# Second attention of a two-block kernel: values with tokens on partitions, head norm by row sums

### Which function is being tuned?

```python
def diff_attend(q, k, v, lam):
    s = jnp.einsum('bqhid,bkhid->bhiqk', q, k) * ATTN_SCALE
    p = jax.nn.softmax(s, axis=-1)
    a = p[:, :, 0] - lam * p[:, :, 1]
    return jnp.einsum('bhqk,bkhe->bqhe', a, v)          # 8 heads, 256 queries, 512 keys, 128 values

def merge_branches(heads, f, ga, gf, subln_g, lam_init, w_ao, w_fo, w_o):
    attn = (rmsnorm(heads, subln_g) * (1.0 - lam_init)).reshape(b, n, V_W)   # norm over each head's 128 values
    fg = f.reshape(b, n, F_GROUPS, F_GROUP_DIM)
    four = jnp.fft.fftn(fg, axes=(1, 3), norm='ortho').real.reshape(b, n, F_W)
    y = jax.nn.sigmoid(ga) * (attn @ w_ao) + jax.nn.sigmoid(gf) * (four @ w_fo)
    return y @ w_o
# then x + g1 * that, a norm, a router, and 16 experts over the chosen tokens
```

### What does the change do?

The attention weights become the stationary operand of the value product and the values the moving one, so each head comes out with 128 tokens on partitions, in two tiles, and its channels along the row. ScalarE squares each head right after it is kept, and the same instruction adds up each row, into 16 columns of `small`. One square root and one reciprocal of 128x16 give the spread; VectorE multiplies the heads by it in four pairs. TensorE then turns the scaled heads back by 16 transposes, and the gain `small[:, 44:45]` is applied where ScalarE and VectorE evict and split them. The product with ones is gone. The first Fourier step takes token tile 1 first, and its waits are split by tile; ScalarE's and VectorE's work behind the loop is put in another order, with ScalarE's square root table fetched ahead of the last head's copy. The squares themselves are written to `c_pad`, which GpSimd zeroes again afterwards. The number of rounds gets a semaphore of its own.

```diff
-                         ("route_max", 1), ("chosen", 1), ("route_diff", 1), ("tables", 10), ("rounds", 1)],
+                         ("route_max", 1), ("chosen", 1), ("route_diff", 1), ("tables", 10)],
...
-        heads = A(2, 2048).rearrange("p (h n) -> p h n", h=8)
-        heads_sq, heads_rms = hall[:, 0], hall[:, 1]
+        heads = A(2, 2048).rearrange("p (t h n) -> p t h n", t=TT, h=8)
+        heads_ss, heads_rms = small[:, 0:16], small[:, 52:68]
+        heads_lo, head_sq = hall_r[:, 0], c_pad[:, :, :].rearrange("p (t a) n -> p t (a n)", t=TT)
...
+            pool.wait_ge(*W("heads_sq", 16))
+            pool.memset(c_pad[:, :, :], 0.0).then_inc(S("w_zero"), 1)
...
-                for k in range(4):
-                    m = mm(ps[:, 1, 0:T], v_all[:, k, h * P:(h + 1) * P], att_t[h % 2][:, k, :], start=k == 0,
-                           stop=k == 3)
+                for t in range(TT):
+                    for k in range(4):
+                        m = mm(ps[:, 1, t * P:(t + 1) * P], att_t[h % 2][:, k, t * P:(t + 1) * P],
+                               v_all[:, k, h * P:(h + 1) * P], start=k == 0, stop=k == 3)
                 m.then_inc(S("att_o"), 1)
...
-            pe.wait_ge(*W("w2_copied", 22))
+            pe.wait_ge(*W("w2_copied", 14))
             pe.wait_ge(*W("att_t", 16))
-            pe.wait_ge(*W("heads_kept", 8))
-            for t in range(TT):
+            for t in (1, 0):
+                if t == 0:
+                    pe.wait_ge(*W("w2_copied", 22))
+                    pe.wait_ge(*W("heads_kept", 8))
                 for g in range(4):
                     m = mm(ps[:, 2 * t + g // 2, (g % 2) * T:(g % 2 + 1) * T], f_t[:, g, t * P:(t + 1) * P],
                            C("dft_d"))
                     if g % 2:
                         m.then_inc(S("dft_1"), 1)
+
+            def turn_heads(j):
+
+                pe.wait_ge(*W("heads_scaled", j + 1))
+                for h in range(2 * j, 2 * j + 2):
+                    for t in range(TT):
+                        m = pe.transpose(ps[:, 4 + j, (h % 2) * T + t * P:(h % 2) * T + (t + 1) * P],
+                                         heads[:, t, h, :], ident)
+                m.then_inc(S("heads_turned"), 1)
+
             pe.wait_ge(*W("att_p", 32))
-            pe.wait_ge(*W("heads_sq", 2))
-            for h in range(8):
-                m = mm(ps[:, 4 + h // 2, (h % 2) * T:(h % 2 + 1) * T], ones, heads_sq[:, h, :])
-                if h % 2:
-                    m.then_inc(S("heads_ss"), 1)
+            turn_heads(0)
+            turn_heads(1)
...
+            turn_heads(2)
+            turn_heads(3)
...
-                            pe.wait_ge(*W("heads_lo", k // 4 + 1))
+                            pe.wait_ge(*W("heads_lo", k // 2 + 1))
...
             def keep_head(h):
                 act.wait_ge(*W("att_o", h + 1))
-                f(heads[:, h, :], ps[:, 1, 0:T], ACT.Copy).then_inc(S("heads_kept"), 1)
-
-            def square_heads(first, last):
-                act.wait_ge(*W("heads_kept", last))
-                f(heads_sq[:, first:last, :], heads[:, first:last, :], ACT.Square).then_inc(S("heads_sq"), 1)
+                f(heads[:, :, h, :], ps[:, 1, 0:T].rearrange("p (t n) -> p t n", t=TT), ACT.Copy).then_inc(
+                    S("heads_kept"), 1)
+
+            def square_head(h):
+                act.wait_ge(*W("heads_kept", h + 1))
+                for t in range(TT):
+                    f(head_sq[:, t, :], heads[:, t, h, :], ACT.Square,
+                      accum_out=heads_ss[:, 8 * t + h:8 * t + h + 1]).then_inc(S("heads_sq"), 1)
...
+                if h:
+                    square_head(h - 1)
             keep_product(21)
-            square_heads(0, 7)
+            fetch(ACT.Sqrt)
             keep_head(7)
-            square_heads(7, 8)
-
+            square_head(7)
+            act.wait_ge(*W("heads_sq", 16))
+            f(heads_rms, heads_ss, ACT.Sqrt, scale=1.0 / P, bias=EPS_COL).then_inc(S("heads_root"), 1)
+
+            act.wait_ge(*W("att_turned", 16))
+            for t in (1, 0):
+                for g in range(2):
+                    act.wait_ge(*W("dft_1", 2 * (1 - t) + g + 1))
+                    f(dft_mid[:, t, 2 * g:2 * g + 2, :], halves(2 * t + g), ACT.Copy).then_inc(S("dft_mid"), 1)
+
+            def heads_high(j):
+                act.wait_ge(*W("heads_turned", j + 1))
+                f(heads_hi[:, 2 * j:2 * j + 2, :], halves(4 + j), ACT.Copy, scale=small[:, 44:45]).then_inc(
+                    S("heads_hi"), 1)
+
+            act.wait_ge(*W("head_gain", 1))
             split(N_FO)
-            act.wait_ge(*W("att_turned", 16))
-            for t in range(TT):
-                for g in range(2):
-                    act.wait_ge(*W("dft_1", 2 * t + g + 1))
-                    f(dft_mid[:, t, 2 * g:2 * g + 2, :], halves(2 * t + g), ACT.Copy).then_inc(S("dft_mid"), 1)
-            for j in range(4):
-                act.wait_ge(*W("heads_ss", j + 1))
-                f(heads_rms[:, 2 * j:2 * j + 2, :], halves(4 + j), ACT.Sqrt, scale=1.0 / P,
-                  bias=EPS_COL).then_inc(S("heads_root"), 1)
+            heads_high(0)
+            heads_high(1)
+            act.wait_ge(*W("att_a", 16))
+            split(N_FO + 1)
             for g in range(2):
                 act.wait_ge(*W("dft_2", g + 1))
                 if g == 0:
@@ -1698,17 +1726,13 @@
                 f(four_t[:, 2 * g:2 * g + 2, :], halves(g), ACT.Copy).then_inc(S("four_t"), 1)
                 act.wait_ge(*W("four_t", g + 1))
                 f(four_hi[:, 2 * g:2 * g + 2, :], four_t[:, 2 * g:2 * g + 2, :], ACT.Copy).then_inc(S("four_hi"), 1)
-            act.wait_ge(*W("att_a", 16))
-            split(N_FO + 1)
+            heads_high(2)
+            heads_high(3)
+            split(N_AO)
             for m in (gf, ga):
                 f(m, m, ACT.Sigmoid).then_inc(S("gates_sig"), 1)
-            for n in range(N_AO, N_O2):
+            for n in range(N_AO + 1, N_O2):
                 split(n)
-                if n == N_AO:
-                    for j in range(2):
-                        s4 = slice(4 * j, 4 * j + 4)
-                        act.wait_ge(*W("heads_normed", j + 1))
-                        f(heads_hi[:, s4, :], heads[:, s4, :], ACT.Copy).then_inc(S("heads_hi"), 1)
...
-            split(N_FO)
-
-            def invert(j):
-                v.wait_ge(*W("heads_root", j + 1))
-                hr = heads_rms[:, 2 * j:2 * j + 2, :]
-                v.reciprocal(hr, hr).then_inc(S("heads_inv"), 1)
-
             def four_rest(g):
                 v.wait_ge(*W("four_hi", g + 1))
                 tt(four_lo[:, 2 * g:2 * g + 2, :], four_t[:, 2 * g:2 * g + 2, :], four_hi[:, 2 * g:2 * g + 2, :],
                    ALU.subtract).then_inc(S("four_lo"), 1)
 
-            invert(0)
-            invert(1)
+            def heads_low(j):
+                v.wait_ge(*W("heads_hi", j + 1))
+                stt(heads_lo[:, 2 * j:2 * j + 2, :], ps[:, 4 + j, :].rearrange("p (f n) -> p f n", f=2), small[:, 44:45],
+                    heads_hi[:, 2 * j:2 * j + 2, :], ALU.mult, ALU.subtract).then_inc(S("heads_lo"), 1)
+
+            v.wait_ge(*W("heads_root", 1))
+            link(v.reciprocal(heads_rms, heads_rms))
+            by_head = heads_rms.rearrange("p (t h) -> p t h", t=TT)
+            for j in range(4):
+                pair = heads[:, :, 2 * j:2 * j + 2, :]
+                tt(pair, pair, by_head[:, :, 2 * j:2 * j + 2].unsqueeze(3).broadcast_to([P, TT, 2, P]),
+                   ALU.mult).then_inc(S("heads_scaled"), 1)
+            v.wait_ge(*W("head_gain", 1))
+            split(N_FO)
+            heads_low(0)
+            heads_low(1)
+            split(N_FO + 1)
             four_rest(0)
-            invert(2)
             four_rest(1)
-            split(N_FO + 1)
-            v.wait_ge(*W("heads_kept", 8))
-            v.wait_ge(*W("head_gain", 1))
-            for j in range(2):
-                if j:
-                    invert(3)
-                v.wait_ge(*W("heads_inv", 2 * j + 2))
-                ho, s4 = heads[:, 4 * j:4 * j + 4, :], slice(4 * j, 4 * j + 4)
-                stt(ho, ho, small[:, 44:45], heads_rms[:, s4, :], ALU.mult, ALU.mult).then_inc(S("heads_normed"), 1)
-                if j:
-                    split(N_AO)
-                v.wait_ge(*W("heads_hi", j + 1))
-                tt(heads_lo[:, s4, :], ho, heads_hi[:, s4, :], ALU.subtract).then_inc(S("heads_lo"), 1)
+            heads_low(2)
+            heads_low(3)
+            split(N_AO)
...
+            v.wait_ge(*W("w_zero", 1))
```

More of the change, by code:

```diff
@@ L165, in build @@
             "act_rms": [("sbo_sq", 2), ("sbo_root", 1), ("y_sq", 2), ("y_root", 1)],
-            "act_tail": [("dft_mid", 4), ("gates_sig", 2), ("heads_hi", 2), ("y_mix_hi", 4),
+            "act_tail": [("dft_mid", 4), ("gates_sig", 2), ("y_mix_hi", 4),
                          ("route_c0", 1), ("route_exp", 2)],
@@ L171, in build @@
```

(10 more changed lines are left out.)

### What does the profiler show before the change?

How to read it: one execution, slowest core, us unless ns; L and a number is a source line. 1 busy time by engine, 2 the same in 40 slices (tenths; PEclk the granted TensorE clock), 3 DMA queues, 4 the chain that set the end, 5 groups by cost and what they waited for, 6 DMA issues and landing times.

```text
span 1209.3 us, 20587 instructions
## 1 busy us (share of the span) xinstructions
PE 1146.7 (95%) x8864; PEld 922.0 (76%) x8864; DVE 604.2 (50%) x767; ACT 446.9 (37%) x532; POOL 51.6 (4%) x37
## 2 busy tenths in 40 slices
PE   6999998998989998999999999999979799999996
PEld 6999997997768747999999999888878544444443
DVE  5544546798534275654456481477486511111114
ACT  6333345752441125434335242466553411111112
POOL 0000000340032000000000000000000000000000
PEclk9999999998999999999999999999999899999998
DMA  9655556452664743655654352433225799999991
GB/s 342 213 175 188 194 177 190 140 166 82 231 255 142 272 166 121 196 187 177 200 179 139 105 175 71 140 105 105 73 97 183 278 364 423 421 421 421 421 422 56
DMA packets 119845, 254.32 MB, mean 210 GB/s; under 512 B 6097, under 2 KB 91361, under 8 KB 107234
## 3 DMA queue, kind: packets, MB, share of 16 engines
q1 hardware_dynamic: 118578, 248.61, 57.6%
q10 hardware_dynamic: 1200, 4.71, 1.1%
HBM read 252.25 MB, written 1.06 MB: 209 GB/s over the span
## 4 chain that ended last, share of the span: by engine, by line
PE 87%; DVE 7%; ACT 3%; issue 1%; DMA 1%; SPq 0%; DVEq 0%; ACTq 0%
PE ps L652 52%; PE ps L633 33%; ACT arena L1309 2%; DMA ring<-in_ffn_gate 1%; DVE ring_r L1804 1%; PE ps L1101 1%; ACT arena_r L1309 1%; DVE arena L2074 1%; DVE arena L1950 1%; ACT L1309 1%; DVE arena L1946 1%; DVE arena L1951 0%; DVE arena L1956 0%; DVE arena L1962 0%; PE ps L640 0%
## 5 line engine op out<-in xcount | busy, mean ns | idle before, releaser
L652 PE MATMUL ps<-hall_r,arena_r 128*128 128x256 f32 x1664 | 301.3, 283 | 2.9 <-DVE hall_r L1810 2.9
L1804 DVE TENSOR_TENSOR ring_r<-ring,arena_r 128x2048 fp32r<-128x2048 f32 x90 | 205.9, 2291 | 194.0 <-ACT arena_r L1309 191.9
L652 PE MATMUL ps<-arena_r 128*128 128x256 f32 (+1 forms) x1280 | 290.1, 322 | 7.4 <-DVE ring_r L1804 4.2
L652 PEld LDWEIGHTS ps<-hall_r,arena_r 128*128 128x128 f32 x1664 | 257.7, 189 | 5.1 <-issue 2.1
L1309 ACT ACTIVATE arena_r<-ring 128x2048 fp32r<-128x2048 f32 x100 | 190.6, 1914 | 159.8 <-PE ps L652 153.7
L652 PE MATMUL ps<-hall_r,ring_r 128*128 128x256 f32 x880 | 247.5, 281 | 0.0
L1309 ACT ACTIVATE arena<-ps 128x512 f32<-128x512 f32 (+4 forms) x147 | 86.1, 597 | 409.5 <-PE ps L652 211.0
L652 PEld LDWEIGHTS ps<-arena_r 128*128 128x128 f32 x1280 | 211.3, 189 | 26.2 <-DVE ring_r L1804 4.4
L633 PE MATMUL ps<-arena 64*64 64x32 f32 (+7 forms) x2360 | 204.7, 301 | 3.7 <-issue 1.5
L633 PEld LDWEIGHTS ps<-arena 128*64 128x64 f32 (+3 forms) x2360 | 135.7, 146 | 72.8 <-issue 62.8
L652 PEld LDWEIGHTS ps<-hall_r,ring_r 128*128 128x128 f32 x880 | 169.0, 192 | 0.9
(11 more groups left out here) (228 smaller groups left out, 922.5 us busy)
## 6 DMA issues: line engine op xcount, KB each, us to landing
ring<-in_w_in SPq DMA_DIRECT2D x35, 1024.0 KB, 5.2
ring<-in_w_exp_gate SPq DMA_DIRECT2D x32, 1024.0 KB, 11.6
arena<-in_w_exp_down SPq DMA_DIRECT2D x32, 1024.0 KB, 11.2
ring<-in_w_mod SPq DMA_DIRECT2D x24, 1024.0 KB, 5.6
ring<-in_ffn_gate SPq DMA_DIRECT2D x22, 1024.0 KB, 5.4
ring<-in_ffn_up SPq DMA_DIRECT2D x22, 1024.0 KB, 5.3
ring<-in_ffn_down SPq DMA_DIRECT2D x22, 1024.0 KB, 5.0
ring<-in_w_exp_up SPq DMA_DIRECT2D x16, 1024.0 KB, 14.1
```

Of the source, the lines that this page charges most:

```text
L652: m = pe.matmul(out_, w[i], h[j], start=start and i + j == 0, stop=stop and j == 1, skip_group_check=group)
L1804: tt(lo(n), slot(n), hi(n), ALU.subtract).then_inc(S("w_lo"), 1)
```

### What were the times without the change?

| | us |
|---|---|
| median of 3 runs | 1210.21 |
| lowest, highest | 1205.83, 1211.66 |
| the profiled execution | 1211.14 |
| its span, first to last instruction | 1209.3 |
| TensorE busy | 1146.7 (95%) |
| VectorE busy | 604.2 (50%) |
| ScalarE busy | 446.9 (37%) |
| GpSimd busy | 51.6 (4%) |
| mean granted TensorE clock | 0.982 of full speed |

### What did the forecast say?

TensorE was taken to bound the kernel, full through eight heads, then stopped at two places set by other engines. Terms +1 - 1.5 - 0.6 - 1.9 - 4.2 - 1.4 = -8.6 us gave 1201.6 us, range 1197.5 to 1206.5.

### Did it help?

The edit saved 1.3% of the run time.

| | before | changed |
|---|---|---|
| median, us | 1210.93 (4 runs) | 1194.53 (4 runs) |
| lowest, highest | 1205.83, 1212.35 | 1191.87, 1197.12 |
| ratio, 95% interval | | 0.9872, 0.9835 to 0.9908 |
| span of the profiled execution | 1209.3 | 1192.9 |
| TensorE busy | 1146.7 | 1141.5 |

The changed kernel is faster by 16.4 us by the medians; the ratio, a separate estimate, gives 15.5 us (11.1 to 20.0). That is about twice what was forecast and outside the range.

A forecast was written before the change was run, and what follows sets the result against it.

The forecast's parts named there:

- the work on the heads: Second attention's heads, inside and behind their loop: all terms together, +1 - 1.5 - 0.6 - 1.9 - 4.2 - 1.4 = -8.6 us.
- routing and experts: Behind the attention: they start on TensorE's progress and loads on released slots, so the shift lasts; no term of their own.
- The narrower value products: Inside the head loop: 16 narrow instructions, 2.1 us at most, for 8 wide ones, 1.89 us; +1 us taken, up to +1.5.
- ScalarE's squares: Inside the head loop: expected not to show; strongest rival, delayed evictions cost TensorE 1.2 us a head, about 1211 us.
- the product with the Fourier result: Behind the head loop: waits 3.2 us for VectorE's reciprocals; its start gains from the terms up to this product.
- transposes instead of the product with ones: Behind the head loop: 16 transposes at 0.13 us, 2.1 us, replace a 3.62 us product; -1.5 us.
- The 0.9 us wait before the first Fourier step: First half of the Fourier product no longer waits for the last head's copy; -0.6 us net of a short new wait.
- the wait before the product: Before the product with the Fourier result, 3.2 us: reciprocal shrinks from 2048 columns to 16; -1.9 us.
- the attention's output product: Its first chunk waits another 4.2 us; VectorE would be a good 6 us early, so -4.2 us.
- The clock: Around the output product's wait: granted clock of 0.89 slows 81 matmuls; -1.4 us should come back with the stop gone.
- the 4.2 us wait: Before the attention's output product: VectorE comes late to the weight's rest after its reciprocals and the head scaling; -4.2 us.

### Why the time fell by twice the forecast

**Main cause of the miss: the semaphore for the number of rounds, which the forecast gave no term.** It priced the work on the heads and said that routing and experts would only shift with it. In the kernel before, TensorE stood still for 4.3 us before the first expert, from the end of the gather to 961.8 us, on a number that VectorE had written at 954.6 us: the wait counted on a semaphore shared with ten table writes, the last of which ended at 960.5. It then ran for 5.2 us at a granted clock of 0.50, so the first 48 matmul instructions of the experts took 13.17 us instead of 10.52. With only this counter changed, the kernel took 1203.99 us against 1209.94, which is 6.0 us by the medians and 6.9 us by the ratio (0.9943, interval 0.9923 to 0.9964). In its trace the part of the span from VectorE's first residual write behind the attention to the end went from 269.0 to 262.0 us, as it did in the changed kernel. With only this counter put back into the changed kernel that part was 268.7 us, and the time was 1199.41 us, which lies inside the forecast's range of 1197.5 to 1206.5.

**Of these 7.0 us, 2.7 are the clock and not the wait.** With dummy products put into the standstill and the wait as it was, the same 48 instructions took 10.52 us, and that last part of the span 266.3 us instead of 269.0. The Trainium skill, "TensorE: Matmul & The Clock Gate", section "HAM oscillation — how this bites in real kernels", describes waits for DMA that throw TensorE back to its low clock, so that the work behind them starts slowly. This trace agrees for a wait on another engine: 0.50 behind 4.3 us of standstill, 1.00 where it was filled.

**The work on the heads: forecast 8.6 us, measured 9.7 us in the profiled executions of the two kernels.** This part runs from the end of the first block to VectorE's first residual write behind the attention. It took 278.9 and 279.0 us in two executions with the changed heads, but 287.4, 288.6 and 290.5 us in three with the heads as before, so the gain is 8.4 to 11.6 us by the execution that is compared, and the forecast is within that. Term by term, in the profiled executions of the two kernels and counted from the end of the first block:
- The narrower value products were put at +1 us for eight heads. They cost 0.06 us a head (1.78 against 1.72), 0.5 us in all, half the term. The last head's values end 0.9 us later (211.1 against 210.2 us), but 0.4 of that is there ahead of the first head's values, and also in another execution of the code before. ScalarE's squares, a possible loss of 1.2 us a head, cost TensorE nothing: it stays busy for 10.0 of 10 us in every window from 790 to 850 us.
- To the product with the Fourier result the forecast had -3.0 us in all (+1 for the values, -1.5 for transposes instead of the product with ones, -0.6 and -1.9 for waits). It starts 3.9 us earlier. The 0.9 us wait before the first Fourier step is gone whole, as no stop was left before the second step, where a short one was expected; the wait before the product fell from 3.2 to 1.2 us; and the 16 transposes took 1.9 us where the forecast allowed 2.1.
- To the attention's output product it had another -4.2 us; it starts 8.2 us earlier in all, so -4.3 here. Right in size.
- The clock: -1.4 us. From there to the attention's residual the gain grows from 8.2 to 9.7 us, with a granted clock of 1.00 from 885 to 900 us where it was 0.89. The mechanism is right, but the size is that of one execution: this stretch took 44.4, 45.9 and 43.2 us in three executions of the code before, the last with the clock at 1.00, and 43.0 in the changed kernel. That 1.4 fits is partly luck.

**One reason was incomplete though its term was right.** The forecast put the 4.2 us wait down to VectorE's reciprocals and its scaling of the heads. With the reciprocals cut from 512 to 16 columns each, which leaves most of the heads' norm out, and nothing else changed, the kernel took 1206.17 us against 1209.94 (ratio 0.9975, interval 0.9959 to 0.9992), the output product started 3.1 us earlier, and 2.2 us of its wait stayed. Only the last of the four reciprocals stands in the chain ahead of that product (3.28 us, cut to 0.17). The chain begins on ScalarE, which the forecast left out: a table load and two sigmoids, 5.0 us, ahead of the split of the weight and of the heads. The changed kernel reaches 8.2 us. It also does those splits first, leaves out the product with ones, and has no second scaling step behind the first split; how these share the other 5.1 us was not run one by one, so ScalarE's part is read from the chain and not shown by a run. The Trainium skill, "VectorE: DVE Perf Modes", section "First, the fixed hardware budget", says that a reciprocal runs as an iterative divide with a repeat count of 8. The trace shows that it is slow, not how it works inside: 3.34 us for 512 columns against 0.69 us for a subtraction of 512, and 0.25 us for 16.

**The sum.** 9.7 us on the heads and 7.0 us on the number of rounds, less 0.3 us by which the first block ended later in that execution, are the 16.4 us between the two spans.

### What carries over to other kernels?

Read every line of a diff as a possible term, a line of bookkeeping too: where events share one counting semaphore, a wait for one of them is a wait for all that are counted ahead of it, and the question is in what order the program makes them. Where a row says "issue" and a busy engine was idle for some us before it, read the chain of waits, which here named the table writes outright. When an engine has stood still behind a long instruction of another, follow the chain to its start before naming the cause: here 2.2 of 4.2 us stayed when the long instructions were cut, and the chain led to a third engine's order of work. And compare executions of the same code before giving a term of 1 or 2 us to a clock: here they differed by 2.7 us in one stretch.

### What did the runs show of the hardware?

- A stop of 4.3 us costs TensorE more than itself, and not always the same: the 48 matmul instructions behind it took 12.00, 12.98 and 13.17 us in the three profiled executions that had it, against 10.52 us without, so 1.5 to 2.7 us on top. The 2.2 us stop of the kernel with short reciprocals was followed by no lower clock in its execution (1.00 from 880 to 900 us).
- The same stop of 3.2 us, before the product with the Fourier result, was followed by a granted clock of 1.00 in one execution of the code before, and by means of 0.57 and 0.50 over the next 4 us in two others. Slower work ahead of a fixed wait costs nothing: the next wait was 4.2, 2.6 and 1.4 us long, and the output product started 244.2, 244.6 and 244.2 us after the end of the first block.
- Between the semaphore's last increment and the first expert matmul 1.31 us went by in the kernel before, where a plain wait takes 0.02 to 0.04 us in the same chain; this wait is followed by the load of a register that sets the loop's count. Where the number was there in time, the gap was zero, as the gather's matmuls were still running.
- The sixteen matmul instructions of a head's values, with 128 columns, go at 0.111 us each (1.78 us), where eight with 256 columns took 1.72 us; so halving the columns and doubling the weight loads cost a head only 0.06 us.
